# Combining the last two expert pairs by slot-by-token products, and reading three row blocks back ahead of the last down weights

## The diff under test

Pair 14 is treated as pair 15 was: it gets its own `choice` and `choiceT`, six of its eight products stand ahead of pair 15's down products, the two for token block 2 stand in the last loop, and its scatter is gone. `choice` is built for four experts in place of two. SyncE waits for the scatters up to pair 13, issues three reads of `y_d`, then the four loads of the last down weights, then the other five reads. VectorE adds the first two blocks ahead of the last pair's hidden product, and the third behind the copy of its turned hidden rows.

```diff
--- before.py
+++ after.py
@@ -255,7 +255,7 @@
         slotp = slotf[:, NT - 1, :].rearrange("p (q z) -> p q z", z=3)
         idx = sb("idx", [P, PAIRS], U32)
         dest = sb("dest", [P, PAIRS], U32)
-        wlast = sb("wlast", [P, 2, NT, 2])
+        wlast = sb("wlast", [P, 2, NT, 4])
         gexp = sb("gexp", [P, NT, NG])
         gsc = sb("gsc", [P, NT, 4])
         tw = sb("tw", [P, NT, 12])
@@ -302,8 +302,8 @@
         ybuf = [ring[:, t, :].rearrange("p (k n) -> p k n", k=2) for t in (1, 4, 2, 5)]
         orow = [ring[:, t, z * D:(z + 1) * D] for t in (8, 11) for z in range(2)]
 
-        choice = gb[:, 1, 0, :].rearrange("p (i s) -> p i s", i=NT)
-        choiceT = gb[:, 1, 1, :].rearrange("p (i t) -> p i t", i=NT)
+        choice = [gb[:, 1, 2 * a, :].rearrange("p (i s) -> p i s", i=NT) for a in range(2)]
+        choiceT = [gb[:, 1, 2 * a + 1, :].rearrange("p (i t) -> p i t", i=NT) for a in range(2)]
 
 
         last_bank = {(0, 0): "P0", (0, 1): "P1", (1, 0): "T0", (1, 1): "T1",
@@ -567,19 +567,23 @@
             pair_down(last_it, 0)
             gate_then_up(PAIRS - 1)
             sp.wait_ge(s_gu, PAIRS - 1)
+            def read_back(i, k):
+                r0 = k * S + i * P
+                sp.dma_start(ybuf[i][:, k, :], y_d[r0:r0 + P, :]).then_inc(s_yg[2 * i + k], 16)
+
+
+            sp.wait_ge(s_down, PAIRS - 2)
+            for j in range(2):
+                sp.wait_ge(s_yst[j], 16 * (PAIRS // 2 - 1))
+            for i, k in read_order[0:3]:
+                read_back(i, k)
             for half in range(2):
                 for z in range(2):
                     src = expert_chunks(E - 2 + z, 0)[2][1]
                     cols = slice(half * 512, (half + 1) * 512)
                     sp.dma_start(lastdown[z][:, :, cols], src[:, :, cols]).then_inc(s_dnlast[half], 16)
-
-
-            sp.wait_ge(s_down, PAIRS - 2)
-            sp.wait_ge(s_yst[0], 16 * (PAIRS // 2))
-            sp.wait_ge(s_yst[1], 16 * (PAIRS // 2 - 1))
-            for i, k in read_order:
-                r0 = k * S + i * P
-                sp.dma_start(ybuf[i][:, k, :], y_d[r0:r0 + P, :]).then_inc(s_yg[2 * i + k], 16)
+            for i, k in read_order[3:]:
+                read_back(i, k)
 
             sp.wait_ge(s_crowd, 1)
             with sp.register("sp_crowd") as r:
@@ -681,7 +685,7 @@
 
                     pool.wait_ge(s_mt, 2 * pair + 2)
                     gather(pair + 2)
-                if pair:
+                if 0 < pair < PAIRS - 1:
 
                     y = pair - 1
                     pool.wait_ge(s_yd, y + 1)
@@ -857,8 +861,9 @@
             last_it = E // 4 - 1
             pair_steps(last_it, 0)
             rows_out(last_it, 0)
-            act.wait_ge(s_choiceT, 1)
-            act.activation(gb[:, 1, 1, :], tbank[0][:], ACT.Copy).then_inc(s_chosen, 1)
+            for a in range(2):
+                act.wait_ge(s_choiceT, a + 1)
+                act.activation(gb[:, 1, 2 * a + 1, :], tbank[a][:], ACT.Copy).then_inc(s_chosen, 1)
             act.wait_ge(s_gatelast, 1)
             act.activation(gate_act[:, 1, :], sbank[1][:, 0:FE], ACT.Silu).then_inc(s_silu, 1)
             act.wait_ge(s_yst[1], 16 * last_it)
@@ -1197,7 +1202,7 @@
 
                         pe.wait_ge(s_yd, PAIRS - 1)
                         pe.wait_ge(s_ya, PAIRS - 1)
-                        pe.wait_ge(s_chosen, 1)
+                        pe.wait_ge(s_chosen, 2)
                         for i, half in last_order[0:4]:
                             pe.matmul(bank[last_bank[(i, half)]][:], ident[:], x2[:, i, half * 512:(half + 1) * 512],
                                       start=True, stop=False)
@@ -1280,24 +1285,29 @@
             down_products(last_it, 0)
 
             pe.wait_ge(s_choice, 1)
-            pe.wait_ge(s_mx, 2 * PAIRS - 1)
-            for i in range(NT):
-                last = pe.transpose(tbank[0][:, i * P:(i + 1) * P], choice[:, i, :], ident[:])
-            last.then_inc(s_choiceT, 1)
+            for a in range(2):
+                pe.wait_ge(s_mx, 2 * PAIRS - 1 + a)
+                for i in range(NT):
+                    last = pe.transpose(tbank[a][:, i * P:(i + 1) * P], choice[a][:, i, :], ident[:])
+                last.then_inc(s_choiceT, 1)
             gate_then_up(PAIRS - 1)
             turn_hidden(last_it, 1)
+
+            pe.wait_ge(s_hidT, PAIRS)
+            for i, half in last_order[0:4] + last_order[6:8]:
+                pe.matmul(bank[last_bank[(i, half)]][:], choiceT[0][:, i, :], yrow[:, 0, half * 512:(half + 1) * 512],
+                          start=(i == NT - 1), stop=False)
             down_products(last_it, 1, final=True)
-            pe.wait_ge(s_chosen, 1)
-            pe.wait_ge(s_yd, PAIRS - 1)
-            pe.wait_ge(s_ya, PAIRS - 1)
             for i, half in last_order:
                 o = bank[last_bank[(i, half)]]
                 cols = slice(half * 512, (half + 1) * 512)
                 if i == NT - 1:
                     pe.wait_ge(s_yg[2 * i + 1], 16)
-                    pe.matmul(o[:], diagonal, ybuf[i][:, 1, cols], start=True, stop=False)
+                    pe.matmul(o[:], diagonal, ybuf[i][:, 1, cols], start=False, stop=False)
                 pe.wait_ge(s_ylast, half + 1)
-                pe.matmul(o[:], choiceT[:, i, :], yrow[:, 1, cols], start=(i == 2), stop=True).then_inc(s_comb, 1)
+                if i == 2:
+                    pe.matmul(o[:], choiceT[0][:, i, :], yrow[:, 0, cols], start=True, stop=False)
+                pe.matmul(o[:], choiceT[1][:, i, :], yrow[:, 1, cols], start=False, stop=True).then_inc(s_comb, 1)
 
             pe.wait_ge(s_crowd, 1)
             with pe.register("pe_crowd") as r:
@@ -1719,16 +1729,16 @@
             pair_steps(1, 1)
             link(dve.tensor_scalar(diagonal, ident[:], comb[:, NT - 1, 1:2], None, ALU.mult))
 
-            mine = slice(E - 2, E)
-            link(dve.tensor_tensor(wlast[:, 0], oh[:, :, 0, mine], tw[:, :, 3:4].to_broadcast([P, NT, 2]), ALU.mult))
-            link(dve.tensor_tensor(wlast[:, 1], oh[:, :, 1, mine], tw[:, :, 4:5].to_broadcast([P, NT, 2]), ALU.mult))
+            mine = slice(E - 4, E)
+            link(dve.tensor_tensor(wlast[:, 0], oh[:, :, 0, mine], tw[:, :, 3:4].to_broadcast([P, NT, 4]), ALU.mult))
+            link(dve.tensor_tensor(wlast[:, 1], oh[:, :, 1, mine], tw[:, :, 4:5].to_broadcast([P, NT, 4]), ALU.mult))
             link(dve.tensor_tensor(wlast[:, 0], wlast[:, 0], wlast[:, 1], ALU.add))
-            for z in range(2):
-                of_slot = choice[:, :, z * CAP:(z + 1) * CAP]
+            for z in range(4):
+                of_slot = choice[z // 2][:, :, z % 2 * CAP:(z % 2 + 1) * CAP]
                 link(dve.tensor_tensor(of_slot, iota_c[:].unsqueeze(1).to_broadcast([P, NT, CAP]),
-                                       rank[:, :, E - 2 + z:E - 1 + z].to_broadcast([P, NT, CAP]), ALU.is_equal))
+                                       rank[:, :, E - 4 + z:E - 3 + z].to_broadcast([P, NT, CAP]), ALU.is_equal))
                 ins = dve.tensor_tensor(of_slot, of_slot, wlast[:, 0, :, z:z + 1].to_broadcast([P, NT, CAP]), ALU.mult)
-                if z == 0:
+                if z < 3:
                     link(ins)
             ins.then_inc(s_choice, 1)
             dve.wait_ge(s_crowd, 1)
@@ -1742,20 +1752,27 @@
             pair_steps(last_it, 0)
             hidden_turned(last_it, 0)
             rows_out(last_it, 0)
+
+            def add_row(i, k, cols, base):
+                return dve.scalar_tensor_tensor(out=x2[:, i, cols], in0=ybuf[i][:, k, cols], scalar=comb[:, i, k:k + 1],
+                                                in1=base, op0=ALU.mult, op1=ALU.add)
+
+            def add_whole(n):
+                i, k = read_order[n]
+                dve.wait_ge(s_yg[2 * i + k], 16)
+                if k:
+                    dve.wait_ge(s_sum, n)
+                add_row(i, k, slice(0, D), x2[:, i, :]).then_inc(s_sum, 1)
+
+
+            for n in range(2):
+                add_whole(n)
             dve.wait_ge(s_silu, PAIRS)
             dve.wait_ge(s_gu, PAIRS)
             dve.tensor_tensor(hid[:, 1, :], gate_act[:, 1, :], sbank[0][:, FE:2 * FE], ALU.mult).then_inc(s_hid, 1)
             hidden_turned(last_it, 1)
 
-            def add_row(i, k, cols, base):
-                return dve.scalar_tensor_tensor(out=x2[:, i, cols], in0=ybuf[i][:, k, cols], scalar=comb[:, i, k:k + 1],
-                                                in1=base, op0=ALU.mult, op1=ALU.add)
-
-            for n, (i, k) in enumerate(read_order[0:3]):
-                dve.wait_ge(s_yg[2 * i + k], 16)
-                if k:
-                    dve.wait_ge(s_sum, n)
-                add_row(i, k, slice(0, D), x2[:, i, :]).then_inc(s_sum, 1)
+            add_whole(2)
 
             for i in range(2):
                 dve.wait_ge(s_yg[2 * i], 16)
```

## The program it belongs to

```python
def hier_moe(h, w_group, b_group, w_expert, b_expert, w_gate, w_up, w_down):
    ...
    comb = g_w * jax.nn.softmax(top_v, axis=-1)
    expert_id = g_idx[:, None] * EXPERTS_PER_GROUP + top_i
    combine = jnp.sum(jax.nn.one_hot(expert_id, N_EXPERTS, dtype=jnp.float32) * comb[..., None], axis=1)
    ...
    for e in range(N_EXPERTS):
        hid = jax.nn.silu(t @ w_gate[e]) * (t @ w_up[e])
        out = out + combine[:, e:e + 1] * (hid @ w_down[e])
...
    x = x + hier_moe(h2, w_group[l], b_group[l], w_expert[l], b_expert[l],
                     w_gate[l], w_up[l], w_down[l])
return rmsnorm(x, ln_f)
```

## Baseline

| what | value |
|---|---|
| time before, median of 3 runs | 615.39 us (614.9 to 619.28) |
| profiled execution, its own time | 616.87 us |
| its span | 615.0 us |
| PE busy | 556.7 us, 91% |
| DVE busy | 202.3 us, 33% |
| ACT busy | 143.6 us, 23% |
| POOL busy | 56.9 us, 9% |
| DMA, mean rate | 242 GB/s |

### One profiled run, no edit

The page is one execution under the profiler, slowest core; times in us unless marked ns, Lnnn a source line. Parts: engine busy times, 40 slices in busy tenths (PEclk is TensorE's granted clock), DMA queues, the critical chain, the costliest instruction groups (busy, mean ns, idle before and its releaser), DMA issues.

```text
span 615.0 us, 7379 instructions
## 1 busy us (share of the span) xinstructions
PE 556.7 (91%) x2682; PEld 291.0 (47%) x2682; DVE 202.3 (33%) x641; ACT 143.6 (23%) x361; POOL 56.9 (9%) x87
## 2 busy tenths in 40 slices
PE   4999999999999999899999799999798768679893
PEld 2844446644576654444556666533333213225441
DVE  1210333335555543434566941121000001001137
ACT  3200223223433452324222212121101102011102
POOL 3100000000000000000000130211201111110103
PEclk8999999999999999999899989999988979889999
DMA  8279991200007001460034769999999999999984
GB/s 310 74 222 353 370 347 59 68 1 1 1 1 311 33 1 69 189 255 36 0 105 155 260 245 404 357 407 413 420 418 418 416 417 417 420 416 378 413 319 188
DMA packets 50067, 148.92 MB, mean 242 GB/s; under 512 B 9214, under 2 KB 21518, under 8 KB 41972
## 3 DMA queue, kind: packets, MB, share of 16 engines
q1 hardware_dynamic: 41212, 140.05, 58.9%
q0 software_dynamic: 4464, 8.10, 3.5%
q10 hardware_dynamic: 4360, 0.36, 0.5%
HBM read 140.36 MB, written 16.29 MB: 255 GB/s over the span
## 4 chain that ended last, share of the span: by engine, by line
PE 72%; DMA 18%; DVE 3%; issue 2%; SPq 2%; ACT 1%; POOL 1%; DVEq 0%; POOLq 0%; ACTq 0%
PE bank_P L947 18%; DMA ring<-in_w_up_dram 14%; PE bank_S L1178 9%; PE bank_P L1055 8%; PE bank_P L958 7%; PE bank_S L986 5%; PE bank_T L1003 3%; PE bank_P L951 2%; PE bank_O L1023 2%; PE bank_P L1242 2%; PE bank_S L1156 2%; PE bank_O L1242 2%; DMA ring<-y_scratch 2%; DMA xo<-in_x_dram 2%; DMA y_scratch<-hrow,dest 1%
## 5 line engine op out<-in xcount | busy, mean ns | idle before, releaser
L947 PE MATMUL bank_P<-hT,ring 128*128 128x512 f32 x256 | 119.9, 601 | 0.0
L758 ACT ACTIVATE sc<-sc,negmax 128x128 f32<-128x128 f32 (+3 forms) x80 | 44.3, 554 | 96.2 <-DVE negmax L1533 96.2
L947 PEld LDWEIGHTS bank_P<-hT,ring 128*128 128x128 f32 x256 | 44.8, 190 | 46.2 <-issue 44.7
L1533 DVE CUSTOM_DVE_ANT_0 sc<-bank_S,gb 128x128 f32<-128x128 f32 (+3 forms) x80 | 36.3, 488 | 76.6 <-PE bank_S L986 37.0
L1178 PE MATMUL bank_S<-ring,lnb 128*64 128x512 f32 x192 | 46.1, 636 | 13.2 <-issue 13.2
L1055 PE MATMUL bank_P<-ring,xo 128*128 128x512 f32 x112 | 53.8, 614 | 0.0
L1178 PE MATMUL bank_S<-ring,pt 128*64 128x512 f32 x160 | 40.9, 671 | 14.1 <-DMA ring<-in_w_up_dram 14.1
L958 PE MATMUL bank_P<-ring,hT 128*128 128x256 f32 x192 | 47.9, 394 | 3.7 <-ACT hT L707 3.7
L1697 DVE COPY sc<-bank_S 128x256 f32<-128x256 f32 x16 | 6.8, 423 | 126.0 <-PE bank_S L1186 126.0
L707 ACT ACTIVATE pt<-bank_T 128x128 f32<-128x128 f32 (+3 forms) x64 | 27.3, 430 | 63.0 <-PE bank_T L1003 62.6
L958 PEld LDWEIGHTS bank_P<-ring,hT 128*128 128x128 f32 x192 | 35.7, 196 | 13.2 <-issue 5.1
(11 more groups left out here) (241 smaller groups left out, 631.7 us busy)
## 6 DMA issues: line engine op xcount, KB each, us to landing
ring<-in_w_up_dram SPq DMA_DIRECT2D x30, 1024.0 KB, 18.7
ring<-in_w_down_dram SPq DMA_DIRECT2D x29, 1024.0 KB, 21.5
ring<-in_w_gate_dram SPq DMA_DIRECT2D x28, 1024.0 KB, 14.0
ring<-in_w_in_dram SPq DMA_DIRECT2D x11, 1024.0 KB, 12.0
ring<-in_w_out_dram SPq DMA_DIRECT2D x4, 1024.0 KB, 10.9
y_scratch<-junk SPq DMA_DIRECT2D x1, 4096.0 KB, 16.6
ring<-y_scratch SPq DMA_DIRECT2D x8, 512.0 KB, 8.6
gb<-table_scratch SPq DMA_DIRECT2D x3, 1024.0 KB, 6.7
```

Source lines behind the costliest of these rows:

```text
L758: act.activation(e, e, ACT.Exp, bias=negmax[:, t:t + 1], scale=-1.0, accum_out=lsum[:, t:t + 1]).then_inc(s_exp, 1)
L947: last = pe.matmul(o[:], w[:, step, (g % 2) * P:(g % 2 + 1) * P], hT[:, step, :], start=(step == 0), stop=(step == KC - 1))
L1533: dve.tensor_tensor_reduce(sc[:, t % 4, 0:nk], sbank[t % 2][:, 0:nk], bias, -1.0, 3e38, ALU.add, ALU.min, negmax[:, t:t + 1]).then_inc(s_b ...
```

## Measured

The edit cost 0.66% of the run time.

The change made the kernel slower. Its median is 620.9 us (4 runs, 620.76 to 621.88) against 615.75 us for the kernel before (4 runs), a ratio of 1.0066 with a 95% interval of 1.0034 to 1.0098. The ratio is not that of the two medians, which would be 1.0084, since one of the four runs before was as long as 619.28 us; the rise is clear of the noise by either. The forecast was 616.8 us, range 613.5 to 619.5.

A forecast was written before the change was run, and what follows sets the result against it. The prediction took VectorE's chain over the banks, started by the first finished bank, to set the end: 615.4 + 1.1 (later chain start) + 0.3 (held hidden product), about 616.8 us, range 613.5 to 619.5.

The forecast's parts named there:

- The price of a product: TensorE before the last down products: four products take 1.88 us, so six early ones take 2.6 to 2.8 us on the path.
- The first bank behind them: After the down products end near 599.2, the first finished bank is ready at 599.7 and starts VectorE's chain.
- VectorE's additions from the banks set the end: Kernel end: VectorE's chain over the banks is about 9.5 us of its own work and starts 1.1 us later than 598.58.
- The other side that the prediction named: Kernel end follows the last read and TensorE, not VectorE: twelve products from 599.2 end near 604.4, about 612.5 us; no separate chance.
- The earlier reads gain nothing at the end: Reads start near 584 instead of 588.2, last lands near 601.5, about 2 us earlier; the gain does not reach the end.
- The down weights behind the reads: Last 2 MB of down weights come behind three reads; they or the second read landing 2 us late gives 619; no separate chance.
- Two additions ahead of the hidden product: They may hold VectorE's last hidden product for some 0.3 us if the second read lands near 590.6.

## Review

### Why the prediction was wrong

The kernel became slower by 5.2 us (620.9 against 615.75 us), where 1.4 us was forecast. The main cause is TensorE's time for the products that the change adds. Eight products of 128x512 in float32 take 0.86 us each; six stand ahead of the last down products and moved their start from 592.91 to 598.05 us. With six more products of that size put into the old kernel at that place and nothing else moved, it took 621.55 us, 1.0081 of the kernel before. The late weights of the last down products are a second cause that runs beside the first and is hidden by it: with all eight products left out, and that pair's rows missing from the result, the kernel still took 619.97 us, and with the products kept and the weights loaded ahead of the reads, as in the old kernel, 622.15 us. Only with both undone was it back at 616.54 us.

**The price of a product was read wrongly, and this is the step that failed.** The prediction took a row of the trace, four matmul instructions in 1.88 us, as four products, and so put the six early products at 2.6 to 2.8 us. The four instructions were two products. The loop of the kernel before has eight products, and the view of its line (count, shortest, median and longest in ns, first and last start) shows them as sixteen instructions:

```profile
L1300 PE MATMUL bank_P<-hrow,gb x4: 592/592/697, 596.5 to 598.7; 128*128 128x512 f32 x4
...
L1300 PE MATMUL bank_T<-hrow,gb x4: 592/592/592, 597.5 to 599.6; 128*128 128x512 f32 x4
...
L1300 PE MATMUL bank_O<-hrow,gb x4: 592/592/592, 600.0 to 601.3; 128*128 128x512 f32 x4
...
L1300 PE MATMUL bank_S<-hrow,gb x4: 592/592/592, 604.6 to 606.7; 128*128 128x512 f32 x4
```

Only two of the eight products write each kind of bank, so each x4 is two products. Instructions overlap (592 ns is the length of one) and start 0.43 us apart, so one product takes 0.86 us, and six take 5.2 us and not 2.6 to 2.8. The trace after the change agrees: six products, 12 instructions, 5.29 us busy. At the full clock (granted 1.00, which is 2.4 GHz) 0.86 us are 2,060 cycles for 512 columns, four for each column. The Trainium skill, on its page "FP8 and Floating Point Precision", section "TensorE Precision Notes", says that true FP32 takes four passes through the array; the trace agrees with four cycles for a column, though it shows them as two instructions. With the right price the prediction's own chain of reasoning gives: down products end at 592.9 + 5.2 + 3.65 = 601.75, and the trace shows 598.05 + 3.65 = 601.70. The first bank behind them, put at 0.5 us, took 1.06 us by the same slip. Together these are 3.1 us of the 3.8 us that the forecast lacked (5.2 against 1.4).

**VectorE's additions from the banks set the end, and a later first bank moves it: right in kind, but by a hair.** The first addition from a bank moved by 4.29 us, less than the 5.14 us of the down products, because before the change the bank was ready at 597.62 and VectorE came to it only at 598.58. What was missed is 0.68 us: coming late, VectorE found the second half of the same block ready when it was done with the first. Once it waits for the first, it waits 0.90 us more for that second half, since two products lie between, and the additions take 10.14 us in place of 9.46.

The other side that the prediction named, an end set by TensorE, was priced with the same slip: twelve products were to take it from 599.2 to 604.4 us, and they took it from 601.64 to 612.20, 10.6 us. So in the change TensorE's last product ended about 0.1 us before VectorE added its bank. In the kernel before it ended at 607.32 and the addition began at 607.35, so neither engine was much ahead of the other.

**The earlier reads gain nothing at the end: right, but the last read was placed wrongly.** It was forecast to land 2 us earlier, near 601.5, and landed at 603.4 against 603.57: the reads did start at 583.7 as forecast, but the last five were issued from 588.4 on, behind the four loads of down weights. With neither products nor late weights the reads started 3.9 us earlier (584.30 against 588.20), the last landed at 601.9, and the time was 616.54 us, ratio 1.0003 (0.9978 to 1.0028). TensorE's old wait of 1.7 us for the last read ran beside VectorE's work: from the last hidden product to the last addition the old kernel took 16.56 us, and this one, without that wait, 16.39.

**The down weights behind the reads: seen as a risk of 2 us, and 2.54 us where they showed.** With the eight products left out the down products waited 2.54 us and then ran 5.18 us in place of 3.65. Their end came 3.6 us later than with the weights loaded first (600.47 against 596.82), and the time was 3.4 us longer (619.97 against 616.54). Not all of this is the weights: in that execution TensorE's clock was granted at 0.50 until 598.3 us, and the first half of the down products took 3.44 us. At the full clock the second half would have waited for its weights until 597.9 and ended at 597.9 + 1.74 = 599.6, so the late weights alone come to an estimated 2.8 us of the 3.6. The cause is the time of issue: in the old kernel these 2 MB were issued from 568.3 us on and filled the stream while pair 13's scatter was in flight; in the change they are issued from 585.0 us on, after a wait for that scatter and behind 1.5 MB of reads. The stream slowed meanwhile: from 574 to 583.7 us the DMA engines moved 293 GB/s with the change and 411 GB/s before it. On the Trainium skill's page "DMA: Bandwidth & Descriptors", section "Queues, rings and completion order", descriptors of one queue are consumed in ring order on each DMA engine, though a later one may finish its write before an earlier one. The traces agree with both: without the products the three reads and the four loads landed in the order of their issue (588.0, 590.0, 591.2, then 593.8, 595.1, 596.5, 597.9), and the second load needed 8.95 us behind the others; in the kernel before the third load landed at 587.2, ahead of the second at 590.4. In the change itself the lateness does not show, as its loads landed from 592.8 to 597.1 and the down products start at 598.05.

**Two additions ahead of the hidden product: no cost.** Two of VectorE's additions of read rows were moved ahead of its last hidden product. The second read landed at 590.06 and its addition ended at 591.2; the hidden product began at 591.28, 0.2 us earlier than the 591.48 of the kernel before. The 0.3 us put down for it were not needed.

**The place of the six products.** With the six moved behind the down products and nothing left out, the kernel took 624.22 us (1.0125): TensorE waited 2.22 us for the first half of the weights and 0.67 us for the second, and did all the work beside these waits. Ahead of the down products the same work fills them. What remains open is the exact order in time of the three slow forms (the change, the change with the weights first, and the change without the eight products), as their intervals overlap.

### What to carry to other kernels

Before a row of the profile is used as a price, count its instructions against the products in the source: a float32 product of 128x512 was two instructions and 0.86 us, and reading it as one halved the cost. Removing a transfer from the path gains only as far as the next thing in line allows; here VectorE's work ended with it, and with the transfer gone and nothing in its place the end of the kernel was 0.17 us shorter, while the work put in its place went on the path nearly in full. And when undoing one suspect changes nothing, undo both before either is acquitted: two branches that end nearly together hide each other.

### What the runs showed of the hardware

A float32 product of 128x512 with a 128x128 stationary stands in the trace as two matmul instructions, each 592 ns long and started 0.43 us apart, so that it takes 0.86 us at a granted clock of 1.00. The same transfers cost nothing or 2.54 us here, by the time of their issue: the last down weights landed by 592.9 us when issued from 568.3 us on, and were not waited for (the down products started at 592.91, their second half some 1.8 us later), and their first half landed at 595.1 when issued from 585.7 us on. The indirect scatter of one pair's rows (128 rows, 0.5 MB) took 7.61 us from issue to landing for pair 14 in the kernel before and 8.38 us for pair 13 in the change.
